# Hybrid decoder layer: norm statistics on ScalarE, later loads of x, second scores ahead of the output projection

## What was changed

Loads of x move from turns 2 to 5 of the 22 to turns 5 to 8; the mixer's nine norm steps move from turns 4 to 12 (one each) to turns 6 to 10 (one, then two each), and the rest of the mixer starts one turn earlier. The mean and variance of the first ("i") and last ("p") norm are computed on ScalarE by two passes with accumulation; VectorE keeps the middle one ("o"). Both copies of x's transposes go to ScalarE. In each tile the second scores come before the previous tile's output projection, with PSUM banks mapped by a table, and GpSimd does the second masks before the middle norm's reciprocal root.

```diff
@@ turns
-            if 2 <= i < 6:
+            if 5 <= i < 9:
                 yield "X"
-            if 4 <= i < 4 + N_HEAD:
+            if i == 6:
                 yield "M"
-            if i >= 3 + N_HEAD:
-                want = rest * (i - 2 - N_HEAD) // (N_GU - 3 - N_HEAD)
+            elif 7 <= i < 11:
+                yield "M"
+                yield "M"
+            elif i >= 11:
+                want = rest * (i - 10) // (N_GU - 11)
@@ banks
-    return (x - T) % 4
+    return BANKS[T % 4][x]        # ((0, 1, 2, 3), (1, 3, 0, 2), (3, 2, 1, 0), (2, 0, 3, 1))
@@ tensor: tiles
                     values(b, j, 0, B(0, T))
                     yield
+                    scores(b, j, 1, (B(1, T), B(2, T), B(3, T)))
+                    yield
                     if j > 0:
-                        o_project(T - 1, (B(1, T), B(2, T)))
-                    yield
-                    scores(b, j, 1, (B(3, T), B(0, T), B(1, T)))
+                        o_project(T - 1, (B(0, T), B(1, T)))
                     yield
@@ scalar
+            def stats(kind, n, src, L):
+                s = ln_st[kind]
+                act.activation(out=OTOK[:], in_=src, func=AF.Identity, accum_out=L[:, 0:1]).then_inc(s, 1)
+                act.wait_ge(s, 4 * n + 1)
+                act.activation(out=L[:, 12:13], in_=L[:, 0:1], func=AF.Copy, scale=-1.0 / D).then_inc(s, 1)
+                act.wait_ge(s, 4 * n + 2)
+                act.activation(out=OTOK[:], in_=src, func=AF.Square, bias=L[:, 12:13], accum_out=L[:, 1:2]).then_inc(s, 1)
+                act.wait_ge(s, 4 * n + 3)
+                act.activation(out=L[:, 15:16], in_=L[:, 1:2], func=AF.Identity, scale=1.0 / D, bias=LN_EPS).then_inc(s, 1)
@@ scalar: ln_head
                 for j in range(4):
+                    T = 4 * b + j
                     if j > 0:
                         copy(j - 1)               # now both halves
+                    act.wait_ge(x_ld[j], 16 * (b + 1))
...
+                    stats("i", T, H[b % 2][:, j, :], LSI[j])
                     yield
                     yield
@@ scalar: last_ln, new
+                for j in range(4):
+                    T = 4 * b + j
+                    act.wait_ge(hres, 8 * b + 4 + j + 1)
...
+                    stats("p", T, H[b % 2][:, j, :], LSP[j])
+                    yield
@@ vector: ln_head
                 for j in range(4):
-                    if j > 0:
-                        copy(j - 1)
-                    dve.wait_ge(x_ld[j], 16 * (b + 1))
...
-                    stats("i", T, Hb[:, j, :], LSI[j])
                     centre("i", T, Hb[:, j, :], LSI[j], 0)
                     yield
                     scale("i", T, Hb[:, j, :], LSI[j], 0)
                     yield
@@ vector: tiles
+                    yield
                     if j > 0:
-                        residual(T - 1, (B(1, T), B(2, T)))
-                    yield
-                    if j > 0:
-                        ln1_stats(T - 1)
-                    yield
-                    if j > 0:
-                        centre("o", T - 1, Hp, LSO[j - 1], 2)
+                        residual(T - 1, (B(0, T), B(1, T)))
+                    yield
                     dve.wait_ge(sq, T + 1)
...
+                    if j > 0:
+                        ln1_stats(T - 1)
                     yield
                     state_add(B(3, T), T + 1)
+                    if j > 0:
+                        centre("o", T - 1, Hp, LSO[j - 1], 2)
@@ gpsimd: tiles
-                    for _ in range(7):
+                    for _ in range(6):
                         yield
-                    if j > 0:
-                        rstd("o", T - 1, LSO[j - 1])
                     masks(b, j, 1)
                     yield
+                    yield
                     pool.wait_ge(ss_rdy, T + 1)
                     pool.tensor_tensor(out=RS[:], in0=SS[:], in1=NHALF[:], op=ALU.pow).then_inc(rs, 1)
+                    if j > 0:
+                        rstd("o", T - 1, LSO[j - 1])
                     yield
```

More of the change, by code:

```diff
@@ L132, in none @@
     yield from ()
+BANKS = ((0, 1, 2, 3), (1, 3, 0, 2), (3, 2, 1, 0), (2, 0, 3, 1))
 def B(x, T):
-    return (x - T) % 4
+    return BANKS[T % 4][x]
 def build(nblk):
@@ L240, in build @@
         mt_tr, mt_ht, mt_v, mt_k, mt_kmt, mt_vm = (sem(n) for n in ("mt_tr", "mt_ht", "mt_v", "mt_k", "mt_kmt", "mt_vm"))
-        tr0, tr1, ht0a, ht0d, ht1a, ht1d = (sem(n) for n in ("tr0", "tr1", "ht0a", "ht0d", "ht1a", "ht1d"))
+        tr0, tr1, ht0lo, ht0hi, ht1lo, ht1hi = (sem(n) for n in ("tr0", "tr1", "ht0lo", "ht0hi", "ht1lo", "ht1hi"))
         (p_q, q_a, q_d, p_k, k_a, k_d, p_vs, vs_rdy, kprev, vprev, p_sc, p_sp, p_sm, e_c, e_p, e_m, m_c, m_p, p_pv,
@@ L353, in ln_head @@
                     pe.wait_ge(ln_b["i"], T + 1)
-                    transposes(H[b % 2][:, j, :], (0, 1) if j % 2 == 0 else (2, 3), tr0, T, (ht0a, ht0d))
+                    transposes(H[b % 2][:, j, :], (0, 1) if j % 2 == 0 else (2, 3), tr0, T, (ht0lo, ht0hi))
                     yield
@@ L358, in projections @@
             def projections(b):
-                pe.wait_ge(ht0a, 4 * b + 4)
-                pe.wait_ge(ht0d, 4 * b + 4)
+                pe.wait_ge(ht0lo, 4 * b + 4)
+                pe.wait_ge(ht0hi, 4 * b + 4)
                 bank(0)
@@ L531, in tiles @@
                 yield
-                o_project(T - 1, (B(1, T), B(2, T)))
+                o_project(T - 1, (B(0, T), B(2, T)))
                 yield
@@ L543, in h_transposes @@
                     pe.wait_ge(ln_b["o"], T + 1)
-                    transposes(H[b % 2][:, j, :], (0, 1) if j % 2 == 0 else (2, 3), tr1, T, (ht1a, ht1d))
+                    transposes(H[b % 2][:, j, :], (0, 1) if j % 2 == 0 else (2, 3), tr1, T, (ht1lo, ht1hi))
                     yield
@@ L551, in ffn @@
                     if fc == 0:
-                        pe.wait_ge(ht1a, 4 * b + 4)
-                        pe.wait_ge(ht1d, 4 * b + 4)
+                        pe.wait_ge(ht1lo, 4 * b + 4)
+                        pe.wait_ge(ht1hi, 4 * b + 4)
                     pe.wait_ge(wgu_ld[n % 2], 16 * (n // 2 + 1))
@@ L671, in copy @@
                     act.activation(out=HT0[:, 0:4, j * 128:(j + 1) * 128], in_=PB[0 if j % 2 == 0 else 2][:].rearrange("p (k t) -> p k t", k=4),
-                                   func=AF.Copy).then_inc(ht0a, 1)
+                                   func=AF.Copy).then_inc(ht0lo, 1)
+                    act.wait_ge(tr0, 2 * T + 2)
+                    act.activation(out=HT0[:, 4:8, j * 128:(j + 1) * 128], in_=PB[1 if j % 2 == 0 else 3][:].rearrange("p (k t) -> p k t", k=4),
+                                   func=AF.Copy).then_inc(ht0hi, 1)
                 for j in range(4):
+                    T = 4 * b + j
                     if j > 0:
                         copy(j - 1)
+                    act.wait_ge(x_ld[j], 16 * (b + 1))
+                    if b > 0:
+                        act.wait_ge(ln_b["i"], T - 3)
+                        if j == 0:
+                            act.wait_ge(p_t, 4 * b)
+                    stats("i", T, H[b % 2][:, j, :], LSI[j])
                     yield
@@ L753, in tiles @@
                     yield
+                    exps(b, j, 1, (B(1, T), B(2, T), B(3, T)))
                     yield
-                    exps(b, j, 1, (B(3, T), B(0, T), B(1, T)))
                     yield
@@ L780, in h_copies @@
                     act.activation(out=HT1[:, 0:4, j * 128:(j + 1) * 128], in_=PB[0 if j % 2 == 0 else 2][:].rearrange("p (k t) -> p k t", k=4),
-                                   func=AF.Copy).then_inc(ht1a, 1)
+                                   func=AF.Copy).then_inc(ht1lo, 1)
                     yield
@@ L793, in ffn, with last_ln @@
                     yield
+            def last_ln(b):
+                for j in range(4):
+                    T = 4 * b + j
+                    act.wait_ge(hres, 8 * b + 4 + j + 1)
+                    if b > 0:
+                        act.wait_ge(ln_b["p"], T - 3)
+                    if j == 0:
+                        act.wait_ge(p_t, min(4 * b + 8, NT))
+                    stats("p", T, H[b % 2][:, j, :], LSP[j])
+                    yield
             setup()
@@ L800, in scalar @@
                 nx = b + 1 < nblk
-                period(turns(nx, b > 0, True), ffn(b), none(), none(),
+                period(turns(nx, b > 0, True), ffn(b), last_ln(b - 1) if b > 0 else none(), none(),
                        mixer(b + 1) if nx else none(), h_copies(b + 1) if nx else none())
+            for _ in last_ln(nblk - 1):
+                pass
         def vector(dve):
@@ L816, in centre @@
             def centre(kind, n, t, L, gi, np_=128):
-                dve.scalar_tensor_tensor(out=t, in0=t, scalar=L[0:np_, 12:13], in1=LNC[0:np_, gi, :], op0=ALU.subtract,
-                                         op1=ALU.mult).then_inc(ln_g[kind], 1)
+                by_act = kind in "ip"
+                if by_act:
```

(18 more changed lines are left out.)

## The program it belongs to

```python
def reference(x, meta_tokens, ...):                # x: (8, 4096, 1024) float32, DEPTH = 1
    h = layer_norm(concatenate([meta, x], axis=1), ln_in_g, ln_in_b)       # norm "i"
    mix = hybrid_mixer(h, ...)
    h = layer_norm(ALPHA * h + mix, ln1_g, ln1_b)                          # norm "o"
    h = layer_norm(ALPHA * h + swiglu(h, ...), ln2_g, ln2_b)               # norm "p"
    return h[:, N_META:]

def hybrid_mixer(h, ...):
    proj = h @ w_in + b_in                         # 1024 -> 2320
    o_s = sliding_window_gqa(q_s, k_s, v_s, sinks) # 8 heads of 64, 2 kv heads, window 128
    o_g = chunked_gla(q_g, k_g, v_g, log_g)        # 4 heads, a running state
    o_g = rms_norm(o_g) * silu(r_g)
    return concatenate([o_s, o_g], -1) @ w_out

def swiglu(h, w_gate, w_up, w_down):               # hidden width 2816
    return (silu(h @ w_gate) * (h @ w_up)) @ w_down
```

## Baseline

| | before |
|---|---|
| median time, us | 2299.12 (2297.66 to 2492.09) |
| profiled execution: time, us | 2293.14 |
| its span, us (slowest core) | 2291.0 |
| busy share PE / DVE / ACT / POOL | 73 / 46 / 19 / 17% |
| mean granted TensorE clock of that core | 0.869 |
| gate and up products (L279, 2,816 matmuls), busy us | 724.9, so 4.1 for a pair of 16 |
| gate eviction on DVE (L1078), ns | 685 |
| product eviction on DVE (L1083), ns | 687 |
| tanh on ACT (L790), ns | 597 |
| share of the chain that ended last: PE / DVE / DMA | 57 / 14 / 11% |

### One profiled run, no edit

The page is one execution under the profiler, slowest core; times in us unless marked ns, Lnnn a source line. Parts: engine busy times, 40 slices in busy tenths (PEclk is TensorE's granted clock), DMA queues, the critical chain, the costliest instruction groups (busy, mean ns, idle before and its releaser), DMA issues.

```text
span 2291.0 us, 26799 instructions; the slowest of 8 cores (2278.6 to 2291.0 us)
## 1 busy us (share of the span) xinstructions
PE 1672.9 (73%) x8472; PEld 789.1 (34%) x8472; DVE 1061.7 (46%) x1783; ACT 443.1 (19%) x759; POOL 395.6 (17%) x359
## 2 busy tenths in 40 slices
PE   1513578778797878869687777978788696878895
PEld 0201333333343423334233333433333343433342
DVE  2412544545545364543645354453645436454533
ACT  0201213310132102320033101321123201331110
POOL 0434200211112110220103111121102201121101
PEclk9666799879998889979898898988999798988997
DMA  9999131114311241103411142112511044111543
GB/s 204 138 101 108 20 129 46 60 31 164 105 44 36 83 165 60 43 27 122 150 48 60 38 161 95 44 42 76 176 57 47 24 132 148 46 51 51 166 137 112
DMA packets 115977, 203.06 MB, mean 89 GB/s; under 512 B 53595, under 2 KB 59627, under 8 KB 115841
## 3 DMA queue, kind: packets, MB, share of 16 engines
q1 hardware_dynamic: 57924, 161.47, 22.0%
q0 software_dynamic: 57920, 39.89, 11.8%
HBM read 207.65 MB, written 34.08 MB: 106 GB/s over the span
## 4 chain that ended last, share of the span: by engine, by line
PE 57%; DVE 14%; DMA 11%; issue 10%; POOL 5%; SPq 1%; DVEq 1%; ACT 1%; POOLq 0%; ACTq 0%
PE PB L279 38%; PE PB L572 13%; DMA wgu_s<-w_ffn_gate 4%; PE PB L288 3%; DMA WGU<-wgu_s 3%; DVE H L825 3%; DMA wd_s<-w_ffn_down 2%; POOL LSP L1124 2%; POOL PT L1166 2%; DMA BTOK<-b_in 1%; DVE SGF L1078 1%; DMA out<-H 1%; DVE VG L1010 1%; DVE HT L907 1%; POOL PT L1169 1%
## 5 line engine op out<-in xcount | busy, mean ns | idle before, releaser
L279 PE MATMUL PB<-HT,WGU 128*128 128x512 bf16 x2816 | 724.9, 419 | 90.4 <-DMA WGU<-wgu_s 82.9
L279 PEld LDWEIGHTS PB<-HT,WGU 128*128 128x128 bf16 x2816 | 295.9, 107 | 493.3 <-issue 239.8
L572 PE MATMUL PB<-WD,AT 128*128 128x512 bf16 x1408 | 313.7, 379 | 1.4 <-DMA WD<-wd_s 1.1
L1078 DVE SCALAR_TENSOR_TENSOR SGF<-SGF,PB 128x512 f32<-128x512 f32 x176 | 120.6, 685 | 348.4 <-ACT SGF L790 348.4
L790 ACT ACTIVATE SGF<-PB 128x512 f32<-128x512 f32 x176 | 105.1, 597 | 770.1 <-PE PB L279 715.6
L572 PEld LDWEIGHTS PB<-WD,AT 128*128 128x128 bf16 x1408 | 135.3, 98 | 168.1 <-issue 17.5
L449 PE MATMUL PB<-VS,PT 128*128 128x65 bf16 x256 | 37.0, 214 | 207.6 <-POOL PT L1169 142.0
L288 PE MATMUL PB<-IDENT,H 128*128 128x128 f32 x512 | 82.4, 315 | 124.8 <-DVE H L825 120.6
L1166 POOL TENSOR_TENSOR PT<-PT,MCUR 128x512 bf16<-128x512 bf16 x64 | 83.9, 1311 | 442.3 <-ACT PT L722 442.3
L279 PE MATMUL PB<-HT,W_IN 128*128 128x512 bf16 (+1 forms) x640 | 147.5, 383 | 12.9 <-DVE HT L907 12.9
L1083 DVE SCALAR_TENSOR_TENSOR AT<-SGF,PB 128x512 bf16<-128x512 f32 x176 | 120.9, 687 | 65.6 <-PE PB L279 55.0
(11 more groups left out here) (135 smaller groups left out, 1810.4 us busy)
## 6 DMA issues: line engine op xcount, KB each, us to landing
WGU<-wgu_s SPq DMA_DIRECT2D x176, 512.0 KB, 3.2
WD<-wd_s SPq DMA_DIRECT2D x176, 256.0 KB, 2.6
H<-x SPq DMA_DIRECT2D x32, 512.0 KB, 4.0
out<-H POOLq DMA_DIRECT2D x32, 512.0 KB, 3.3
wgu_s<-w_ffn_gate POOLq DMA_DIRECT2D x22, 256.0 KB, 20.7
wgu_s<-w_ffn_up POOLq DMA_DIRECT2D x22, 256.0 KB, 20.9
wd_s<-w_ffn_down POOLq DMA_DIRECT2D x22, 256.0 KB, 18.5
W_IN<-w_in POOLq DMA_DIRECT2D x1, 4640.0 KB, 42.5
```

The costliest lines, as they stand in the source:

```text
L279: i = pe.matmul(out_ap, lhsT=l, rhs=r, start=(idx == 0), stop=(idx == n - 1))
L572: i = pe.matmul(PB[4 + j][:, :], lhsT=AT[:, fc, j * 128:(j + 1) * 128], rhs=WD[n % 3][:, sub, :], start=(fc == 0), stop=(fc == NFC - 1))
L1078: dve.scalar_tensor_tensor(out=SGF[:], in0=SGF[:], scalar=1.0, in1=PB[pg][:, :], op0=ALU.add, op1=ALU.mult).then_inc(sgx, 1)
```

## On the chip

The edit saved 4.6% of the run time.

| | before | after |
|---|---|---|
| median time of all four executions, us | 2300.76 | 2195.18 |
| ratio to before, 95% interval | | 0.954 (0.952 to 0.956) |
| span of the profiled core, us | 2291.0 | 2193.6 |
| busy share PE / DVE / ACT / POOL | 73 / 46 / 19 / 17% | 75 / 43 / 29 / 16% |
| mean granted TensorE clock of that core | 0.869 | 0.893 |

The account below looks back on a forecast made before the run. TensorE was taken to pace a repeating 266 us period, with holes where the change acts. Gains of 13 and about 9 us make 22 us a period, over about 6.7 periods 147 us: likeliest 2150 us, range 2085 to 2230.

Parts of the forecast that it names:

- the first term: From feed-forward start to the projections: 72 us replace 89, one 4.1 us pair left for the mixer, 13 us a period gained.
- The seven pairs ahead of the first input tile: Gate/up pairs at the feed-forward's start: four turns with the last norm and three bare pairs at 4.1 us make 30 us.
- The loop of an input tile: Transposes, ScalarE copies and statistics, then VectorE's centring, evictions and scaling: an estimated 10.6 us, 42 us for four tiles.
- ScalarE's statistics: In the last norm, VectorE keeps only evictions, centring, scaling and small gaps: 4.4 us a turn instead of 6.3.
- 82.9 us of waiting for weights and 120.6 for normalised x: TensorE's holes between feed-forward start and projections; later x loads should remove most of the weight wait.
- slower outcome: ScalarE's loop takes 16 us a tile and the mixer merely exchanges waits: 15 us more a period, 2400 us; chance 0.05 slower.
- I expect half to return: Mixer tiles: of the 4.6 us a tile mask wait, half returns as VectorE's attention output limits; about 9 us a period gained.

## Looking back

### Why the prediction held in its range, and where its sum was wrong

It forecast 2150 us (2085 to 2230) and a faster kernel; the kernel took 2195. It priced two gains: 13 us a period between the start of the feed-forward and the projections, and 9 us among the mixer's four tiles. The period lost 14.3 us (265.8 to 251.5), all of it in the first place.

- **The main cause of the measured gain is the new list of turns: later loads of x together with two norm steps a turn.** That list alone, put into the kernel before, took 2188 us, ratio 0.951, against 0.954 for the whole change. (The list also starts the rest of the mixer one turn earlier, which was not tried apart.)
- **The two halves need each other.** Only the late loads, in the kernel before: 2286 us, ratio 0.989. Only those loads put back early, in the kernel after: 2268 us, 73 of the 105 us lost. With two norm steps a turn, eight gate/up pairs come ahead of the first input tile. They need their weights at once, which early x loads hold up on SyncE's queue while they wait for stores (142.5 us in all, holes of 7.59 and 6.33 us in one period). With one norm step a turn, the weights come in time but TensorE waits for normalised x instead (161.0 us, from 120.6), since a whole gate/up pair stands in the chain of each input tile: from one tile's transposes to the next took 13.4 us in the mean, and 8.1 with the whole list in the same kernel. The dense steps in the kernel before, with early loads and nothing else, were not run.
- **Right: the first term, 72 us in place of 89 from the start of the feed-forward to the projections.** The six full periods gave 70.6 in place of 86.2. The seven pairs ahead of the first input tile were to take 30 us and took 30.6 in the mean, by two errors that cancelled: the four turns with the last norm took 15.7 us instead of 17.6, and the three bare pairs 14.9 instead of 12.3, as they waited for weights while the DMA engines, moving stores, x and weights together, were busy (71% in the period shown). The loop of an input tile was to take 10.6 us and took 9.1.
- **Right in part, for the wrong reason: ScalarE's statistics.** The prediction credited them with turns of the last norm of 4.4 us instead of 6.3. The turns did shrink, to 4.1 us, but weights then set the pace at one pair every 4 to 6 us, and in the input tiles ScalarE's statistics lengthen the loop. With the statistics back on VectorE the first tile came 3.5 us later in a period (41.0 against 37.5 us), but the loop fell from 9.1 to 7.3 us, and the kernel was 23 us faster, 2172.
- **Two figures of the prediction that do not say what they seem to.** Its 82.9 us of waiting for weights and 120.6 for normalised x are sums over the whole run; in the period that it describes they were 11.8 and 13.7. And its slower outcome, a ScalarE loop of 16 us a tile, gives by its own terms (30, 64 and one pair of 4 against 89) about 9 us more a period and not 15.
- **The step that failed: "I expect half to return", 9 us a period for the reordered tiles.** All of it returned. The wait of the second value products for masks fell from 142 to 9 us over the run, and waits for VectorE's state and attention output rose from 61 to 199. (About half of either is the list of turns: with it alone they stood at 78.5 and 133.) With only the tile order put back the kernel took 2191 to 2193 us, the same. The term was worth 60 us (9 times 6.7), more than the 45 us by which the forecast was too low.
- **What sets the tile instead:** the middle norm on VectorE, done ahead of the work that frees two PSUM banks for the next scores. Moved behind that work, with nothing else changed, the four tiles fell from 108.5 to 98.9 us and the kernel to 2123.

"Perfetto Trace Analysis" of the Trainium skill (Identifying Performance Opportunities, Optimization Strategy) says that the same gap, repeating on the engine that should be saturated, can mean that PSUM has no room for the next tile. The trace agrees that banks end these gaps, but here no bank had to be added: freeing them earlier, by order alone, was worth 72 us (2195 to 2123).

### What to carry to other kernels

When a woven schedule puts a chain of small steps between large products, look at which product the chain runs through: two steps in one turn can take the product out of the chain, where spreading the steps puts it in. Here an x load that waited for a store held the weight loads issued behind it by the same engine (142.5 us of waiting in all), so place such a transfer where its wait has already ended. Before pricing a reorder by the wait that it hides, follow what else releases the next instruction of that engine: a wait whose successor is almost as late only changes its name.

### What the runs showed of the hardware

- TensorE stood for 3.65 and 3.68 us in a tile of the kernel after, with one 0.38 us matmul between. The granted clock was 1.00 up to the end of the first hole (932.5 to 936.5 us), 0.50 at the end of the second (939.5 to 940.6), and 0.56 over the eight projection matmuls behind it, which took 3.38 us. Eight such matmuls without a hole ahead took 1.89 at a granted clock of 1.00 (948.4 to 950.3): that is the lower of the clock's two levels (1.2 GHz) for most of the first eight, and the upper (2.4 GHz) for the others. The mean of these 512-column matmuls is 459 ns in the kernel after (before: 393). With the list of turns alone, and the old tile order, it was 447 ns, so the reorder is not what slowed most of them.
- ScalarE's pass over 1,024 columns with accumulation took 1.05 us (Identity) or 1.15 us (Square with a bias), and each is followed by a read of the accumulator of 0.19 us. With the two small operations the statistics of a tile took 3.1 us; VectorE's four instructions took 1.9.
- GpSimd's power of one column took 1.37 to 1.46 us where the engine stood waiting for its input, and 0.56 us where the input was there before the engine came to it (the profile's spans of this engine are rough).
